# Decay rows spread over the partitions by two fp32r products in place of one fp32 product

**Profiler page.** One profiled execution on the slowest core, in us unless ns is written; L12 is line 12 of the kernel. 1 busy time (PEld: TensorE's weight loads), 2 busy tenths in 40 slices (PEclk: granted clock), 3 DMA queues, 4 the chain that ended last, 5 costly groups with the idle time before them and its releaser, 6 DMA issues.

```text
span 1918.0 us, 22779 instructions
## 1 busy us (share of the span) xinstructions
PE 1730.5 (90%) x9178; PEld 1111.9 (58%) x9178; DVE 640.4 (33%) x1393; ACT 553.4 (29%) x1064; POOL 518.9 (27%) x654
## 2 busy tenths in 40 slices
PE   6999999999998788788889999999999978878887
PEld 3888997899532222222258889879985322222223
DVE  3197345874300000011143853558741000100011
ACT  4435453333421011110144444432443101101011
POOL 1787344384100000000047764424840000000000
PEclk9999999999999999999999999999999999999999
DMA  9635434566999999999973254345667999999996
GB/s 356 169 110 178 178 123 155 184 221 221 385 427 426 426 429 426 427 426 427 416 209 132 100 207 172 117 162 180 239 237 307 429 426 427 428 425 427 426 427 251
DMA packets 121512, 567.78 MB, mean 296 GB/s; under 512 B 21824, under 2 KB 31296, under 8 KB 96320
## 3 DMA queue, kind: packets, MB, share of 16 engines
q1 hardware_dynamic: 110624, 543.91, 71.8%
q10 hardware_dynamic: 9920, 20.84, 2.9%
q0 software_dynamic: 864, 1.58, 0.2%
HBM read 550.57 MB, written 15.73 MB: 295 GB/s over the span
## 4 chain that ended last, share of the span: by engine, by line
PE 59%; DMA 36%; DVE 2%; ACT 2%; issue 0%; POOL 0%; ACTq 0%; SPq 0%; DVEq 0%
PE banks L818 32%; PE banks L1403 11%; DMA work<-in_w_gate 8%; DMA ring<-in_w_up 6%; DMA work<-in_w_up 6%; DMA ring<-in_w_down 6%; DMA ring<-in_w_gate 5%; DMA work<-in_w_down 3%; PE banks L824 2%; PE banks L1168 1%; PE banks L1152 1%; PE banks L1372 1%; ACT work L1508 1%; DMA work<-in_x_sample 1%; PE banks L1129 1%; PE banks L1108 1%
## 5 line engine op out<-in xcount | busy, mean ns | idle before, releaser
L759 POOL TENSOR_TENSOR ring_fp32r<-ring,ring_fp32r 128x256 fp32r<-128x256 f32 x592 | 466.6, 824 | 810.4 <-ACT ring_fp32r L1508 809.8
L1403 PE MATMUL banks<-ring,work 128*64 128x512 f32 x1776 | 402.7, 597 | 77.3 <-DMA ring<-in_w_gate 33.5
L818 PE MATMUL banks<-xT_fp32r,ring_fp32r 128*128 128x384 f32 x1280 | 344.4, 342 | 2.1 <-POOL ring_fp32r L759 1.9
L1403 PEld LDWEIGHTS banks<-ring,work 128*64 128x64 f32 x1776 | 122.3, 136 | 336.2 <-issue 198.8
L1508 ACT ACTIVATE work<-banks 32x512 f32<-32x512 f32 (+5 forms) x352 | 178.6, 526 | 407.3 <-PE banks L1403 250.7
L1403 PE MATMUL banks<-work 128*64 128x512 f32 x972 | 224.0, 597 | 40.2 <-DMA work<-in_w_gate 14.7
L818 PEld LDWEIGHTS banks<-xT_fp32r,ring_fp32r 128*128 128x128 f32 x1280 | 233.2, 188 | 13.5 <-issue 5.0
L818 PE MATMUL banks<-hT_fp32r,ring_fp32r 128*128 128x384 f32 x640 | 214.7, 336 | 0.0
L2476 DVE SCALAR_TENSOR_TENSOR xT<-banks,mod,xT 128x128 f32<-128x128 f32 (+1 forms) x128 | 47.0, 413 | 445.1 <-PE banks L1439 444.7
L1508 ACT ACTIVATE ring_fp32r<-ring 128x1024 fp32r<-128x1024 f32 (+1 forms) x164 | 154.4, 970 | 72.3 <-PE banks L818 66.7
L1403 PEld LDWEIGHTS banks<-work 128*64 128x64 f32 x972 | 67.1, 137 | 179.1 <-issue 111.0
(11 more groups left out here) (329 smaller groups left out, 1708.1 us busy)
## 6 DMA issues: line engine op xcount, KB each, us to landing
ring<-in_w_up SPq DMA_DIRECT2D x38, 2048.0 KB, 30.6
ring<-in_w_gate SPq DMA_DIRECT2D x37, 2048.0 KB, 30.5
ring<-in_w_down SPq DMA_DIRECT2D x36, 2048.0 KB, 30.2
ring<-in_w_in SPq DMA_DIRECT2D x28, 2048.0 KB, 8.3
ring<-in_w_ada SPq DMA_DIRECT2D x20, 2048.0 KB, 8.7
work<-in_w_down SPq DMA_DIRECT2D x20, 2048.0 KB, 30.5
work<-in_w_gate SPq DMA_DIRECT2D x18, 2048.0 KB, 30.5
work<-in_w_up SPq DMA_DIRECT2D x16, 2048.0 KB, 30.6
```

Of the source, the lines that this page charges most:

```text
L759: ins = pool.tensor_tensor(rounded(w_), w_, rounded(hi_), ALU.subtract)
L818: mm = pe.matmul(dst, a_, b_, start=(first and i == 0), stop=(last and i == 2))
L1403: mm = pe.matmul(dst[64 * hf:64 * hf + 64, :], x(k), w[kk][:, 512 * hf:512 * hf + 512], start=(k == 0), stop=(k == KC - 1), tile_position= ...
```

**Starting point.**

| what | value |
|---|---|
| time, median of 3 (lowest to highest) | 1920.85 us (1917.56 to 1922.9) |
| profiled execution: its own time, its span | 1919.84 us, 1918.0 us |
| granted TensorE clock | 0.996 |
| busy: PE, PEld, DVE | 1730.5 us (90%), 1111.9 us (58%), 640.4 us (33%) |
| busy: ACT, POOL | 553.4 us (29%), 518.9 us (27%) |
| transfers in the expert stages | 426 to 429 GB/s in nearly every slice |

**Task.**

```python
# mLSTM, per head and direction
dmat = jnp.where(tril, b[..., :, None] - b[..., None, :] + it[..., None, :], -jnp.inf)
s = jnp.einsum('blhd,bshd->bhls', qc, kc) * jnp.exp(dmat - mt[..., None])
...
# SSD, per head and direction
seg = jnp.where(tril, acum[..., :, None] - acum[..., None, :], -jnp.inf)
scores = jnp.einsum('blhn,bshn->bhls', cc, bc) * jnp.exp(seg)
```

**Patch.** VectorE copies the identity into COLS and ROWS into ROWH, both rounded to fp32r, and subtracts ROWH from ROWS into ROWL, also fp32r. All three lie in the scratch tile W2. Each row is then spread by two fp32r products that accumulate in the same bank.

```diff
@@ the tiles
         RSTD = W2[:, 0:T]
+
+        ROWH = W2[:, 0:T]
+        ROWL = W2[:, T:2 * T]
+        COLS = W2[:, 2 * T:2 * T + 128]
@@ TensorE, decay_row(kind, c)
                     r = 32 * kind + 64 * d + h
-                    pe.matmul(PS[:, 4 + c % 4, 0:T], ident[:, r:r + 1].broadcast_to([128, 128]), ROWS[:, 0, :], start=True, stop=True)\
+                    column = rounded(COLS[:, r:r + 1].broadcast_to([128, 128]))
+                    pe.matmul(PS[:, 4 + c % 4, 0:T], column, rounded(ROWH), start=True, stop=False)
+                    pe.matmul(PS[:, 4 + c % 4, 0:T], column, rounded(ROWL), start=False, stop=True)\
                         .then_inc(sem["row_out"], 1)
@@ VectorE, behind the lambda of the differential branch
                 TS(LAM[:, 3:4], LAM[:, 2:3], -lam_init, None, ALU.add).then_inc(sem["dfn_ready"], 1)
                 dve.wait_ge(sem["dfn_ready"], l + 1)
+                dve.tensor_copy(rounded(COLS), ident)
+                dve.tensor_copy(rounded(ROWH), ROWS[:, 0, :]).then_inc(dve_step, 1)
+                dve.wait_ge(dve_step, step())
+                TTo(rounded(ROWL), ROWS[:, 0, :], rounded(ROWH), ALU.subtract)
```

**Outcome.** The kernel needs nearly the same time, 0.26% less.

| | before | changed |
|---|---|---|
| median of 15 runs (lowest to highest) | 1920.85 us (1916.33 to 1926.99) | 1915.55 us (1910.83 to 1920.95) |
| ratio, with its 95% interval | | 0.9974 (0.9961 to 0.9986) |
| profiled execution: its own time, its span | 1919.84 us, 1918.0 us | 1917.09 us, 1915.3 us |
| granted TensorE clock, profiled execution | 0.996 | 0.993 |
| busy PE, DVE | 1730.5 us, 640.4 us | 1724.9 us, 644.4 us |

The kernel is 5.3 us faster in the medians; the interval reaches from 2.7 to 7.5 us. The prediction said 8.5 us less, 1912.3 us, with a range of 1907.5 to 1918.

A forecast was written before the change was run, and what follows sets the result against it. TensorE was taken as the bound across the scan stage in both layers. Removing 20.6 us and adding 11.1 frees 9.5 us; 9.5 - 1.0 = 8.5 us less gives 1912.3 us, range 1907.5 to 1918.

The forecast's parts named there:

- 32 rows at 0.645 us replaced by 64 passes at 0.174, 9.5 us freed: Scans of both layers, TensorE: 20.6 us of fp32 rows removed, 11.1 us of fp32r passes added, freeing 9.5 us.
- the chain of waits as unbroken through TensorE: Scan stage, both layers: the chain of waits was said to run through TensorE without a break, making it the bound.
- At most half a microsecond per layer comes back as a new wait: Second decay loop: TensorE comes 2.4 us sooner, VectorE has 1.3 us slack and moves forward too; at most half a microsecond returns.
- VectorE's three operations, 1.2 us per layer in an idle gap of 1.6: Behind the lambda step: about 1.2 us added, fitting VectorE's wait for first neighbourhood scores (1.65 and 1.55 us), costing nothing.
- The gain passes through the transfer-bound expert stages: Behind the scan: jobs, branch product and weight-slot freeing follow TensorE, so the expert stage starts earlier by the same amount.
- small loss: Behind the scan: the freed time was to reach the expert stage with a small loss, given no separate size.

**Why the prediction was right, and where it was off.**

The main cause of the gain is the one that was forecast. TensorE is the limit in nearly all of both scans, and a row spread by two fp32r passes costs it 0.35 us in place of 0.645: the first scan of a layer fell from 28.78 to 26.40 us. The time fell from 1920.85 to 1915.55 us, a ratio of 0.9974 (0.9961 to 0.9986), inside the range, but the gain of 5.3 us is 3.2 short of the 8.5 forecast. Two losses explain that: a new wait, of which the forecast had only part, and a lower TensorE clock, which it did not have.

- **32 rows at 0.645 us replaced by 64 passes at 0.174, 9.5 us freed: right.** The first scan of a layer went from 28.78 to 26.40 us at full clock, 2.38 us for eight rows, 0.298 us each, where 0.645 less twice 0.174 was forecast. With the second product left out too, four rows took 0.69 us less, 0.17 each. The forecast also read the chain of waits as unbroken through TensorE; it has one break in the first scan of each layer, 0.3 us of TensorE waiting for VectorE, in both kernels alike, so the sum isn't touched. The Trainium skill, "TensorE: Matmul & The Clock Gate", section "Wait — 56ns, not 53.3ns?", gives N / 2.4 GHz plus 2.5 ns from one matmul to the next, an estimate of 162.5 ns for 384 columns. The trace's 174 ns (24 passes in 4.17 us) is longer, and is what holds here.
- **"At most half a microsecond per layer comes back as a new wait": wrong in size.** It was 1.1 us per layer, and the second scan gained 1.26 us in place of 2.4. The forecast looked at the end of that scan only, where VectorE had 1.3 us of slack, and at VectorE only. The wait arose in the middle: TensorE reached its second scores earlier and stood 1.06 us for a weighted head, whose exponential waited behind 1.3 us of job work on ScalarE. With ScalarE's job moved behind that exponential the wait shrank to 0.3 us, and the stretch from 18.12 to 17.4 us. With this term at its measured size, where the forecast took off 1.0 us, the sum is 9.5 - 2.2 = 7.3 us.
- **VectorE's three operations, 1.2 us per layer in an idle gap of 1.6: conclusion right, size wrong.** They took 2.3 us, and the first neighbourhood scores were read 0.84 us late. The estimate came from a 256-column operation of 0.41 us; by its columns alone it would already give 1.4 us, and it was taken where GpSimd was idle, while GpSimd worked beside these three. One fp32 operation of 128x512 in the same trace took 0.69 us mostly without GpSimd and 1.11 us beside it. The delay cost nothing, as TensorE had jobs queued there. With these operations alone and the old fp32 rows, the ratio was 1.0004 (0.9991 to 1.0016), and the first row started at 296.33 us against 296.34.
- **The gain passes through the transfer-bound expert stages: right.** Once the clock is taken out, the 7.3 us that the scans give arrive. With a wait ahead of the rows filled by 1.3 us of extra TensorE work in both kernels, the changed one is 7.3 us faster (means 1910.83 and 1918.11 us). The "small loss" of the forecast isn't seen; with about 1.2 us of uncertainty either way, one below that isn't excluded.
- **TensorE's granted clock: not in the forecast, about 2.3 us.** The mean clock fell from 0.9951 (39 runs of before) to 0.9935 (15 runs of the changed kernel); the two means are uncertain by about 0.0003 and 0.0005. Within the changed kernel's own runs 0.001 of clock goes with 1.4 us, so 0.0016 is worth 2.3 us, and at an equal clock of 0.995 the fitted lines are 6.8 us apart. 7.3 - 2.3 = 5.0 us stands beside 5.3 us between the medians of the comparison and 4.6 us between the means of those two sets. The two sets weren't taken together; the changed kernel with only ScalarE's order moved, which ran beside 26 of the 39, had 0.9928.

That the change itself lowers the clock rests on these measurements. With fp32r rows and the wait of 1.33 us ahead of them, all three kernels profiled (the changed one, the one with a single product and the one with ScalarE's order moved) ran at 0.74 over 20 us at the start of layer 0's scan. The two with fp32 rows and the same wait (the kernel before, and the one with VectorE's operations added) ran at 1.00 there. The shorter the rows, the lower the mean: 0.9951 with fp32 rows, 0.9935 with two fp32r products, 0.9912 with one. VectorE's operations with fp32 rows left it at 0.9945, which leans the same way but is only 0.001 from 0.9935. Filling the wait brought the changed kernel to 0.9960 and 0.9968 and to 1911.05 and 1910.05 us, while it gave the kernel before only 1.7 us. The clock falls elsewhere too: by slices of 10 us, the eight profiled runs spent 10 to 21 us at half clock outside the first scans, in no order that goes with the rows. Inside the first scans it was 3 us in each of the two with fp32 rows, 10, 10 and 21 us in the three with fp32r rows and the wait, and none in the three with the wait filled.

What stays open is which property of the shorter rows counts. TensorE was busy for the same 18.35 us of the 20 in both kernels, so its busy share over that stretch doesn't tell them apart; and with fp32 rows the clock did fall in layer 1 (0.91), only for a shorter time, which cost its first scan there 1.5 us. In the changed kernel's profiled run layer 1 was spared altogether. The drops are frequent, not certain, and only the mean over runs can be put down to the change.

**What to carry to other kernels.**

Where TensorE is the limit, a broadcast by a repeated identity column cost about half as much in two fp32r parts as in fp32 (0.35 against 0.645 us for 384 columns), and two conversions and a subtraction on a less busy engine paid for it. Take the price of such operations from a stretch where the same engines are busy beside it. Price such a gain wait by wait, not from the slack at the end of the stretch: ask at each point in the middle which engine delivers last once TensorE comes early, and what else that engine has queued ahead. When TensorE's work gets shorter right behind one of its short waits, read the granted clock of that stretch over many runs, and fill the wait with other TensorE work if it falls.

**What the runs showed of the hardware.**

- A wait of TensorE of 1.33 us was followed, in three of three profiled kernels with fp32r rows behind it, by about 10 us at half clock in layer 0, which cost the changed kernel 4.5 us. Two extra products, 1.3 us once per layer, were followed by no drop there in all three profiled runs with them, two with fp32r rows and one with fp32 rows.
- VectorE's operations between two scratch tiles took longer while GpSimd split a weight tile. One fp32 operation of 128x512 took 0.69 us with GpSimd idle for more than half of it and 1.11 us beside it, 2.2 ns per column. The fp32r subtraction of 128x384 took 0.97 us beside it, 2.5 ns per column, and the conversion of 128x384, with one input, 0.90 us (2.3). An fp32 operation of 128x768 with GpSimd idle took 0.96 us, 1.25 ns per column. These rows put most of the length down to GpSimd and little to the type; it is argued from them, as no run had the three operations without GpSimd.
